# A dense expert layer by pairs of blocks: two U products, then two outputs, and activations handled for both blocks at once

## What was changed

Blocks are taken in pairs q, 64 of them, 8 to a turn. TensorE computes the two U products of the next pair, then the two outputs of this one. The pairs whose hidden values are ready ahead are those with q % 4 == 3 counted from 0 (two blocks of eight, as one of four before). The multiplication by the gate matrix, the rounding and the remainder of the activations are done for both blocks in one operation each, of 2 x 320 elements; the activations have two buffers of a pair each, As and As2. U and V are still rounded block by block, in two buffers each. The order of the U tiles in memory follows.

```diff
+        a_pairs = [As, As2]                      # As2 [P, 2, 2 * ET]
         def a_part(A, w):
-            return A.rearrange("p (t w) -> p w t", w=2)[:, w, :]
+            return A.rearrange("p a (t w) -> p w a t", w=2)[:, w, :, :]
+        def is_early(q):
+            return q % EVERY == EVERY - 1
+        def hidden_index(q):
+            return 6 * (q // EVERY) + 2 * (q % EVERY)
 # TensorE
-                for d in range(BODY):
-                    nxt = d + 1
-                    if nxt % EVERY != EVERY - 1 and not (last and nxt == BODY):
-                        i = nxt - nxt // EVERY
-                        hidden(g * LATE + (EARLY + i), i % 2)
...
-                        output(g * BODY + d, d % 2, first and d == 0)
+                for q in range(PAIRED):
+                    if not is_early(q + 1) and not (last and q == PAIRED - 1):
+                        for i in range(hidden_index(q + 1), hidden_index(q + 1) + 2):
+                            hidden(g * LATE + (EARLY + i), i % 2)
...
+                        for e in range(2):
+                            output(g, q, e, first and q == e == 0)
 # ScalarE, a pair
+                    for e in range(2):
+                        if not is_early(q):
+                            i = hidden_index(q) + e
+                            act.wait_ge(u_done, g * LATE + (EARLY + i + 1 + 2))
+                            if e == 0:
+                                act.wait_ge(alo_ready, g * PAIRED + (q + 1))
+                            f(gel[:, e, :], ps[:, 6 + e, 0:ET], ACT.Gelu).then_inc(gel_ready, 1)
+                        if nxt:
+                            i = hidden_index(q + 1) + e
+                            round_u(g * LATE + (EARLY + i), e, g * (LATE // 2) + (EARLY + i) // 2)
...
+                    act.wait_ge(a_ready, g * PAIRED + (q + 1 + 4))
...
+                    f(a_part(a_pairs[q % 2], 0), act_t, ACT.Copy).then_inc(ahi_ready, 1)
+                    for e in range(2):
...
+                            act.wait_ge(v_done, g * BODY + (2 * q + e + 1))
+                        f(Vl[:, 0, :] if final else Vs[:, e, 0, :], vraw[:, q % 2, e, :], ACT.Copy).then_inc(vhi_ready, 1)
 # VectorE
+            rest_u(EARLY + 1, 1)
+            for p in range(XT // 2):
+                g, q = divmod(p, PAIRED)
+                u_next = [g * LATE + (EARLY + hidden_index(q + 1) + e) for e in range(2)
+                          if not is_early(q + 1) and p + 1 < XT // 2]
+                for n in u_next[0:1]:
+                    rest_u(n, 0)
+                weigh(p)                         # both blocks
+                for n in u_next[1:2]:
+                    rest_u(n, 1)
+                rest_a(p)                        # both blocks
+                rest_v(p, 0)
+                rows(2 * p)
+                rest_v(p, 1)
+                rows(2 * p + 1)
```

More of the change, by code:

```diff
@@ L51 @@
 LATE = BODY - BODY // EVERY
+PAIRED = BODY // 2
 FILLED = PIECES - FIRST
@@ L128, in build @@
         nsink = sb("nsink", [P, HEADS])
+        place = ExitStack()
+        As2 = place.enter_context(nc.sbuf_tensor("As2", [P, 2, 2 * ET], f32r))
+        place.close()
         attnT = sb("attnT", [P, PAIRS, T])
@@ L275, in build, with early_pairs @@
         Vl = Us[:, 0, :, :]
-        Al = xs[:, 0, :, :].rearrange("p k t -> p (k t)")[:, 0:2 * ET]
+        a_pairs = [As, As2]
         def a_part(A, w):
-            return A.rearrange("p (t w) -> p w t", w=2)[:, w, :]
+            return A.rearrange("p a (t w) -> p w a t", w=2)[:, w, :, :]
[3 more added lines that the diff above has]
+            return 6 * (q // EVERY) + 2 * (q % EVERY)
+        def early_pairs(words):
+            n = -(-words // ET) - 1
+            return 4 * (n // 2) + 4
         gap_bank = [n if n < 2 else 6 + n % 2 for n in range(XT)]
@@ L503, in load_g @@
             def load_g(g, q, part):
-                sp.wait_ge(a_ready, g * BODY + q * GRUN)
+                sp.wait_ge(a_ready, g * PAIRED + q * (GRUN // 2))
                 h = slice(4 * part, min(4 * part + 4, FILLED))
@@ L510, in load_turn @@
             def load_turn(g, last=False, first=False):
-                i = 0
-                for e in range(BODY // 2):
+                for e in range(PAIRED):
                     if last and e == 7:
-                        sp.wait_ge(a_ready, XT)
+                        sp.wait_ge(a_ready, XT // 2)
                         sp.dma_start(g2row, hsave[:, TB * D:(TB + 1) * D]).then_inc(h_here, 16)
@@ L525, in load_turn @@
                         load_g(g, 2, e - 5)
[L526 to L530, removed]
+                    if not is_early(e + 1):
+                        for i in range(hidden_index(e + 1), hidden_index(e + 1) + 2):
+                            if not (last and i >= LATE - 2):
+                                sp.wait_ge(ulo_ready, g * LATE + i + 1)
+                                load_u(g * LATE + (EARLY + 2 + i), i % 2)
             sp.wait_ge(ulo_early, EARLY - GAP + 1)
+            for i in range(2):
+                sp.wait_ge(ulo_ready, i + 1)
+                load_u(EARLY + 2 + i, i)
             load_turn(0, first=True)
@@ L537, in _ @@
                 sp.wait_ge(h_saved[e], 16 * (TB + 1))
-            sp.wait_ge(alo_ready, EVERY * (-(-8 * D // ET)) + 3)
+            sp.wait_ge(alo_ready, early_pairs(8 * D) + 1)
             load_turn(TURNS - 1, True)
@@ L600, in fetch @@
                 if r == NROWS:
-                    pool.wait_ge(alo_ready, EVERY * (-(-4 * D // ET)) + 3)
+                    pool.wait_ge(alo_ready, early_pairs(4 * D) + 1)
                 table, places, c = (pu, u_row, r) if r < NROWS else (pv, v_row, r - NROWS)
@@ L957, in _, with output_block @@
                         hidden(n, n % 2, True)
-            def output_block(o, b, a_parts, v_parts, last=False, opens=False):
+            def output_block(e, b, a_pair, v_parts, last=False, opens=False):
                 if b == 0:
-                    both = a_parts[:, 0:P]
+                    both = a_pair[:, e, 0:P]
                     pairs = ((both, 0), (both, 1))
                 else:
-                    hi, lo = (a_part(a_parts, w)[:, HALF + (b - 1) * P:HALF + b * P] for w in range(2))
+                    hi, lo = (a_part(a_pair, w)[:, e, HALF + (b - 1) * P:HALF + b * P] for w in range(2))
                     pairs = ((hi, 0), (hi, 1), (lo, 0))
@@ L978, in fold_halves, with output @@
                 return mm
-            def output(o, e, opens=False):
-                pe.wait_ge(alo_ready, o + (1 + 3))
-                pe.wait_ge(vlo_ready, o + (1 + 4))
+            def output(g, q, e, opens=False):
+                pe.wait_ge(alo_ready, g * PAIRED + (q + 1 + 1))
+                pe.wait_ge(vlo_ready, g * BODY + (2 * q + e + 1 + 4))
                 for b in range(DB):
-                    mm = output_block(o, b, As[:, e, :], Vs[:, e, :, :], False, opens)
+                    mm = output_block(e, b, a_pairs[q % 2], Vs[:, e, :, :], False, opens)
                 mm.then_inc(v_done, 1)
             def last_two():
-                o = XT - 2
-                pe.wait_ge(alo_ready, o + (1 + 3))
-                pe.wait_ge(vlo_ready, o + (1 + 4))
+                pe.wait_ge(alo_ready, XT // 2 + 1)
+                pe.wait_ge(vlo_ready, XT - 2 + (1 + 4))
                 for b in range(DB):
-                    output_block(o, b, As[:, 0, :], Vs[:, 0, :, :])
+                    output_block(0, b, a_pairs[1], Vs[:, 0, :, :])
                     if b == 0:
-                        pe.wait_ge(alo_ready, o + (2 + 3))
-                        pe.wait_ge(vlo_ready, o + (2 + 4))
-                    output_block(o + 1, b, Al, Vl, True).then_inc(v_done, 1)
+                        pe.wait_ge(vlo_ready, XT - 2 + (2 + 4))
+                    output_block(1, b, a_pairs[1], Vl, True).then_inc(v_done, 1)
                     if b == 1:
@@ L1002, in dense_turn @@
             def dense_turn(g, last=False, first=False):
-                for d in range(BODY):
-                    nxt = d + 1
-                    if nxt % EVERY != EVERY - 1 and not (last and nxt == BODY):
-                        i = nxt - nxt // EVERY
-                        hidden(g * LATE + (EARLY + i), i % 2)
-                    if last and d == BODY - 2:
+                for q in range(PAIRED):
+                    if not is_early(q + 1) and not (last and q == PAIRED - 1):
+                        for i in range(hidden_index(q + 1), hidden_index(q + 1) + 2):
+                            hidden(g * LATE + (EARLY + i), i % 2)
+                    if last and q == PAIRED - 1:
                         pe.wait_ge(gel_ready, XT + 2)
@@ L1011, in dense_turn @@
                         fold_halves(acc_ext, gath, begins=True)
-                    if last and d >= BODY - 2:
-                        if d == BODY - 1:
-                            last_two()
-                    else:
-                        output(g * BODY + d, d % 2, first and d == 0)
```

(74 more changed lines are left out.)

## The program it belongs to

```python
def peer(xn, w_pq, sub_keys, u, v):          # xn 512 x 1024, u and v 16384 x 1024, float32
    ...                                      # 8 heads pick 16 experts each for every token
    def block(args):
        xt, it, gt = args                    # tokens, expert indices, gate weights
        ue = jnp.take(u, it, axis=0)
        act = jax.nn.gelu(jnp.einsum("td,tkd->tk", xt, ue), approximate=False) * gt
        ve = jnp.take(v, it, axis=0)
        return jnp.einsum("tk,tkd->td", act, ve)
...
h = h + gate1 * (merged @ w_out)             # convolution and attention branches, before it
n2 = rms_norm(h, g_norm2) * (1 + scale2) + shift2
h = h + gate2 * peer(n2, w_pq, sub_keys, peer_u, peer_v)
return rms_norm(h, g_final)
```

## The kernel as it stood

| | us |
|---|---|
| median of 3 runs | 1611.33 |
| range | 1608.43 to 1615.07 |
| the profiled execution's own time | 1613.13 |
| its span | 1611.3 |
| TensorE busy in the span | 1516.6 (94%) |
| VectorE busy | 1426.3 (89%) |
| ScalarE busy | 626.9 (39%) |
| GpSimd busy | 671.5 (42%) |
| chain that ended last, by engine | PE 42%, DVE 39%, issue 8%, DMA 7% |

### Profiler output for the unedited kernel

One profiled execution on the slowest core, in us unless ns is written; L12 is line 12 of the kernel. 1 busy time (PEld: TensorE's weight loads), 2 busy tenths in 40 slices (PEclk: granted clock), 3 DMA queues, 4 the chain that ended last, 5 costly groups with the idle time before them and its releaser, 6 DMA issues.

```text
span 1611.3 us, 22277 instructions
## 1 busy us (share of the span) xinstructions
PE 1516.6 (94%) x7567; PEld 1237.8 (77%) x7567; DVE 1426.3 (89%) x2807; ACT 626.9 (39%) x942; POOL 671.5 (42%) x475
## 2 busy tenths in 40 slices
PE   5999999999999899988999999899999999999987
PEld 3787774675556699987888888787887888888875
DVE  6787886873999899967999999899999999999996
ACT  4235554232112366653333343333333333333333
POOL 0000000001555200015667767676566677888840
PEclk8899999989999899998999999999999999999999
DMA  9442214542221156688999999999999999999991
GB/s 354 157 159 79 79 53 166 221 164 96 73 91 56 65 190 216 211 298 316 410 412 409 403 402 410 406 385 412 361 383 402 384 396 408 408 405 411 411 397 67
DMA packets 125388, 448.19 MB, mean 278 GB/s; under 512 B 11840, under 2 KB 32640, under 8 KB 112640
## 3 DMA queue, kind: packets, MB, share of 16 engines
q1 hardware_dynamic: 68448, 243.21, 39.9%
q0 software_dynamic: 55424, 201.42, 31.8%
q10 hardware_dynamic: 1440, 2.62, 0.4%
HBM read 421.44 MB, written 25.69 MB: 277 GB/s over the span
## 4 chain that ended last, share of the span: by engine, by line
PE 42%; DVE 39%; issue 8%; DMA 7%; ACT 2%; POOL 0%; DVEq 0%; SPq 0%; ACTq 0%
PE ps L905 13%; PE ps L676 10%; PE ps L969 6%; PE ps L667 6%; DVE low L1912 5%; DVE Us L1851 4%; DVE Vs L1868 3%; DVE low L1909 3%; PE ps L832 3%; DVE big L1881 3%; DMA low<-pu,eidx 3%; DVE low L1839 2%; DVE low L1881 2%; DVE As L1872 2%; DMA big<-pu,eidx 2%
## 5 line engine op out<-in xcount | busy, mean ns | idle before, releaser
L905 PE MATMUL ps<-xs,Us 128*128 128x320 f32 x2832 | 451.4, 316 | 46.8 <-DVE Us L1851 45.3
L969 PE MATMUL ps<-Vs,As 128*128 128x512 f32 x2032 | 492.5, 396 | 1.6 <-DVE As L1872 1.6
L905 PEld LDWEIGHTS ps<-xs,Us 128*128 128x128 f32 x2832 | 430.9, 192 | 71.9 <-issue 43.2
L969 PEld LDWEIGHTS ps<-Vs,As 128*128 128x128 f32 x2032 | 388.4, 193 | 77.5 <-issue 3.2
L603 POOL DMA_INDIRECT big<-pv,eidx x192 | 307.0, 1599 | 115.9 <-issue 45.5
L603 POOL DMA_INDIRECT low<-pu,eidx x96 | 138.0, 1438 | 238.1 <-ACT graw L1306 165.7
L603 POOL DMA_INDIRECT big<-pu,eidx x96 | 146.1, 1522 | 65.1 <-DVE colv L1881 34.5
L1868 DVE TENSOR_TENSOR Vs<-big,Vs 128x1024 fp32r<-128x1024 f32 x127 | 154.7, 1218 | 13.6 <-ACT Vs L1337 10.3
L667 PE MATMUL ps<-big 128*128 128x512 f32 (+1 forms) x416 | 159.9, 544 | 0.0
L1912 DVE SCALAR_TENSOR_TENSOR low<-big,low 128x1024 f32<-128x1024 f32 x128 | 157.0, 1278 | 1.3 <-DMA big<-pv,eidx 1.3
L557 POOL TENSOR_TENSOR xs<-big,xs 128x320 fp32r<-128x320 f32 x8 | 6.6, 860 | 362.5 <-ACT xs L1203 362.5
(11 more groups left out here) (231 smaller groups left out, 1956.4 us busy)
## 6 DMA issues: line engine op xcount, KB each, us to landing
big<-puT SPq DMA_DIRECT2D x128, 512.0 KB, 3.7
big<-pvP SPq DMA_DIRECT2D x64, 1024.0 KB
big<-stream SPq DMA_DIRECT2D x31, 1024.0 KB, 4.9
gmat<-big SPq DMA_DIRECT2D x10, 2048.0 KB, 8.3
graw<-gmat SPq DMA_DIRECT2D x30, 512.0 KB
low<-wada SPq DMA_DIRECT2D x28, 512.0 KB, 4.6
work<-wada SPq DMA_DIRECT2D x14, 512.0 KB, 5.3
graw<-gmat SPq DMA_DIRECT2D x15, 256.0 KB
```

The costliest lines, as they stand in the source:

```text
L905: mm = nc.tensor.matmul(ps[:, 6 + e, 0:ET], a, xs[:, b, k, :], start=(k == 0 and a is hi and b == 0), stop=(k == KT - 1 and a is lo))
L969: mm = nc.tensor.matmul(ps[:, 2 * b + half, :], a, v_parts[:, w, half * T:(half + 1) * T], start=(opens and i == 0), stop=(last and i == l ...
```

## Forecast, written ahead of the run

TensorE was taken to set the dense stage's pace, with VectorE and DMA nearly full. A quarter of the U products' 46.3 us of waits, 12 us, was to go: 1611 - 12 = 1599 us, 8 in 10 between 1578 and 1624.

## Measured

New time over old: 1.0058, so slower.

The kernel with the change takes 1622.43 us (median of 7 runs, 1617.77 to 1626.23), the one before 1611.33 us in the same comparison: a ratio of 1.0058, 95% interval 1.0041 to 1.0076. It is slower by 0.6%. The profiled execution has a span of 1621.2 us, before 1611.3.

A forecast was written before the change was run, and what follows sets the result against it.

The forecast's parts named there:

- What bounds the stage: Dense stage, from about 700 us: TensorE 49.23 and VectorE 49.42 of 50 us, DMA 411 GB/s; TensorE sets the pace.
- Fewer waits for U remainders: TensorE's U products in the dense stage: a quarter of their 46.3 us of waits goes, 12 us.
- That a V buffer's refill about fits into one output product: Where two output pairs stand together: refill within about 3.9 us, some three VectorE row operations between the two V remainders.
- That ScalarE is off the path: Dense stage: ScalarE's work does not set the time; no cost was counted for it.
- That the start of the stage stays: Start of the dense stage, with its transfers: unchanged; no gain or loss counted.
- The merged operations: VectorE in the dense stage: 128 operations fewer at 0.15 us each, at most 19 us of its time, less for overlap.
- The other side: V remainders around row operations late at 16 places, about 1.2 us each, weighting delays rows: about 1630 us; slower: 0.22.

## Looking back

### Why the prediction was wrong

The main cause of the slowdown is the order of the work that came with the pairs, not the operations merged over both blocks: two output pairs stand together at 16 places, each V buffer has to be refilled within one output product there, and VectorE, which forms the remainder of V after ScalarE's rounding, came to it late. TensorE's output products wait 28.6 us for V remainders where they waited for none before. With only the order changed, in VectorE's sequence at these places and at the start of the stage, the kernel with the change (the pair kernel) takes 0.9942 of the earlier kernel's time instead of 1.0058.

The forecast was 1599 us, faster; the pair kernel takes 1622 us, slower. That lies within the stated 1578 to 1624 us, near its upper end, but on the wrong side of the earlier kernel's 1611.

- **What bounds the stage: right.** The forecast saw TensorE, VectorE and DMA all close to full. With VectorE's operations on gathered rows cut to 64 of 1024 columns, both kernels reach only 0.988 to 0.989 of the time, with DMA at 409 GB/s and TensorE busy for 96 to 97%. The Trainium skill, page "HBM Reference", section "Specifications (TRN2)", has a core that streams alone at about 425 GB/s; the most that any 50 us stretch here shows is 412, near that and a little below.
- **Fewer waits for U remainders: right in kind, and under-sized.** A quarter of 46.3 us was to go, 12 us. Of the 46.3 us 29.9 are left, and without the single wait at the start of the stage 37.4 us fell to 16.8.
- **That a V buffer's refill about fits into one output product: the step that failed.** The forecast allowed 3.9 us, with three row operations between the two V remainders. Three row operations (3.7 us) and a remainder (1.2 us) already take 4.9 us in the traces, so it fits only if VectorE starts on them a microsecond before the buffer is free. It did not, for what stands ahead in its sequence: the last rows of the pair before, the weighting, an idle 0.85 us for ScalarE's rounding, and the remainder of the activations. At the place examined VectorE also had four rows, not three, and came to the second remainder at 1373.14 us for a block that was rounded at 1369.86. At others a row operation first waited for its gathered row, up to 2.09 us. TensorE waits 20 times, 28.6 us in all, up to 3.7 us: 15.8 us of it for the first V remainder of such a place, which the forecast did not price, and 12.7 us for the second. With rows moved from between the two remainders the waits for the second are gone, and those for the first are 20.6 us.
- **That ScalarE is off the path: wrong at these places.** Its rounding of the activations keeps VectorE idle for 11.9 us there. In the kernel before, a V remainder stood between the weighting and the remainder of the activations at every block and covered this rounding (0.0 us idle); the pair kernel puts both V remainders behind. The forecast did not weigh this move. With a row operation put into the gap the ratio is 1.0029 instead of 1.0058, and most of the idle time turns up at other waits of VectorE. The V remainder put back there was not tried.
- **That the start of the stage stays: wrong, for 3 to 4 us.** One output product had filled part of the wait for a U tile there. Two U products now come first, and the wait grew from 8.9 to 13.1 us. With the first pair's outputs ahead of them it is 4.5 us, and the kernel takes 1.0035 instead of 1.0058.
- **The merged operations: right in kind, small in worth.** The bound was 19 us; undone, they cost VectorE 8.8 us and the kernel 3.7 us (1.0081 against 1.0058, with overlapping intervals). The Trainium skill, page "VectorE: DVE Perf Modes", section "Rules for kernel authors", says to keep down the number of VectorE operations; the trace agrees, with 0.82 us for one of 640 elements where two of 320, back to back, take 56.8 / 64 = 0.89.
- **The other side: half of it came.** The forecast's way to a slower kernel was late V remainders around the rows at 16 places, and a weighting that waits for both blocks' activations; it priced this at 1630 us and gave a slower kernel a chance of 0.22. The late remainders came, at 14 places, and the time was 1622 us. The wait of the weighting did not: VectorE's waits for activations there fell from 12.4 to 1.9 us. That 1622 stands so near to 1630 is in part luck, as more than half of the V waits are for the first remainder and the start's loss was not in that price.

How the loss divides is settled only roughly: the single changes of order are worth 0.41% (three rows moved behind the next U remainder), 0.29% (the gap filled) and 0.23% (the start), each uncertain by some 0.2%. Moving the three rows alone mostly exchanged V waits for U waits (28.6 to 22.5 and 16.6 to 24.1 us). What more V buffers would bring was not tried.

### What to carry to other kernels

When work is regrouped so that two uses of a double buffer become neighbours, write down the sequence of the engine that refills it, from the last operation ahead to the second refill, and compare it with the consumer's time: idle time for another engine's answer, filler work, and the filler's own waits for transfers all count. An engine can be late with a refill though it is half idle, if operations that wait for transfers stand ahead of it: with the row operations cut to a sixteenth TensorE still waited 19.1 us for V remainders. An operation merged over two blocks saves little (here 8.8 us of 900). When operations are regrouped, check that independent work still stands where a round trip between engines was hidden. Place filler behind the refills, not between them, and try such changes of order together, since one alone may just move the wait.

### What the runs showed of the hardware

- With the row operations cut to 64 columns, a lone core's DMA held 409 GB/s for 700 us and 412 in single 50 us stretches, at a share of 1.02, with gathered rows of 4 KB and tiles of 0.25 to 1 MB mixed; uncut, the two kernels are at 400 and 398.
- Back-to-back VectorE operations overlap in the rows: 128 operations of 320 elements take 56.8 us in the kernel with the merging undone (0.44 each) though one lasts 0.484 us, so that an operation merged into its neighbour saves (56.8 - 52.4) / 64 = 0.07 us and not the 0.15 us that the durations of single operations suggest.
- A wait of TensorE can cost twice. Behind the wait of 1.93 us the 16 output matmuls took 5.53 us instead of 4.0, and the granted clock was 0.73 and then 0.66 of full, a mixture of the levels of 2.4 and 1.2 GHz, where it had been 1.00 until the products went on (stretch table of the kernel with the change):

```profile
1369.00:1374.40 5.40, 3.49 (x15) 2.53 (x14) 5.40 (x6) 2.76 (x3) 3.88 (x3) 1.00 1.02 404
1374.40:1377.20 2.80, 2.78 (x9) 2.28 (x10) 2.80 (x3) 0.00 (x0) 2.19 (x3) 0.73 1.03 413
1377.20:1380.00 2.80, 2.80 (x10) 2.20 (x10) 2.80 (x4) 0.00 (x1) 2.42 (x2) 0.66 1.02 407
```

  Five of the 20 waits for V remainders (1.80, 1.93, 2.33, 2.61 and 3.74 us) have products some 1.6 us slower behind them. The others, as those of 1.90 and 1.92 us before products of 4.00 us at 932.18 and 1315.44, cost nothing more.
